# Decode logits of four sequences at once, in four column groups of the PE array, in a hybrid decoder step

### What does this kernel compute?

```python
def sparse_attend(q, iq, iw, q_pos, k_all, v_all, ik_all, k_pos, topk):
    ...
    _, idx = lax.top_k(score, topk)
    ...
    logits = jnp.einsum('btngd,btsnd->btngs', qg, kg) * HEAD_DIM ** -0.5
    p = jax.nn.softmax(logits, axis=-1)
    o = jnp.einsum('btngs,btsnd->btngd', p.astype(vg.dtype), vg)
...
mix = jnp.concatenate([rms_norm(out_a, lw['gn_lru_g']), rms_norm(out_b, lw['gn_att_g'])], axis=-1) @ lw['w_out']
x = x + g1[:, None, :] * mix
h2 = modulate(rms_norm(x, lw['ln2_g']), sh2, sc2)
ff = (jax.nn.silu(h2 @ lw['w_gate']) * (h2 @ lw['w_up'])) @ lw['w_down']
```

### What was edited?

The 8 sequences are handled in two rounds of four. In a round each sequence's product has 32 output columns of the PE array for itself: its queries are 32 columns wide, 16 of which are in use over the two rounds, and its rows lie at partitions 32q and up of PSUM. The keys of a round lie side by side in SBUF (`kbT`, now four sequences wide), and turned keys go to banks 4 and 5 or to banks 6 and 7. The softmax therefore has 128 rows, 64 of them in use, and the tables that spread the mask and gather the probabilities follow this layout. Of the squares of the attention group, GpSimd adds those of the first seven token tiles as soon as they are there, and DVE adds the last tile's. The order of the work on PE, ACT and DVE is changed, as is the split of a reload of the residual (`xT`), and which slot of the ring a sequence's pages take.

```diff
+DECODE_ORDER = (2, 3, 0, 1, 4, 5, 6, 7)
+DECODE_BANK = (4, 4, 6, 4, 6, 4, 4, 4)
+DECODE_AFTER = {1: 1, 3: 2, 4: 3, 5: 4, 6: 7, 7: 8}
...
-        kbT = [at(f"kbT{i}", [P, NKEY], RP + 39744 + 4160 * i) for i in range(2)]
+        kbT = at("kbT", [P, 4, NTOK], RP + 31552)
-        dlg = at("dlg", [64, NKEY], RP + 48064)
+        dlg = at("dlg", [P, NKEY], RP + 48064)
...
+        decode_rows = ident.rearrange("p (q n) -> p q n", q=4)[:, :, 0:16]
...
             sp.wait_ge(s_hd, NG)
-            sp.dma_start(xT[:, 0:3, :], spill[:, 0:3, :]).then_inc(s_spill, 16)
+            sp.dma_start(xT[:, 0:1, :], spill[:, 0:1, :]).then_inc(s_spill, 16)
             for b in range(2, 4):
                 pages(vpg, "cache_v", s_ivp[b // 2], b)
             for g in range(SLOTS, 6):
                 load_out(g)
-            sp.wait_ge(s_dlg, NB + 1)
+            sp.wait_ge(s_dlg, 3)
             sp.wait_ge(s_spill, 32)
-            sp.dma_start(xT[:, 3:5, :], spill[:, 3:5, :]).then_inc(s_spill, 16)
+            sp.dma_start(xT[:, 1:5, :], spill[:, 1:5, :]).then_inc(s_spill, 16)
...
+            earlier = [gsq[1][:, n, 0:(NTT - 1) * P] for n in range(LT)]
+            pool.wait_ge(s_gsq, LT + 2)
+            pool.tensor_tensor(earlier[0], earlier[0], earlier[1], ALU.add)
+            pool.wait_ge(s_gsq, 2 * LT)
+            pool.tensor_tensor(earlier[2], earlier[2], earlier[3], ALU.add)
+            pool.drain()
+            pool.tensor_tensor(earlier[0], earlier[0], earlier[2], ALU.add).then_inc(s_gse, 1)
...
-            def page_keys_out(b):
-                act.wait_ge(s_dkt, b + 1)
-                if b >= 2:
-                    act.wait_ge(s_dlg, b)
-                s = b % 2
-                nc.scalar.copy(kbT[s][:, 0:1024], ps[:, 4:6, :].rearrange("p b n -> p (b n)")).then_inc(s_dke, 1)
-                if b == 0:
+            def page_keys_out(n):
+                act.wait_ge(s_dkt, n + 1)
+                if n == 4:
+                    act.wait_ge(s_dlg, 2)
+                bank = DECODE_BANK[n]
+                nc.scalar.copy(kbT[:, DECODE_ORDER[n] % 4, 0:1024],
+                               ps[:, bank:bank + 2, :].rearrange("p b n -> p (b n)")).then_inc(s_dke, 1)
+
+            def new_keys_out(r):
+                if r == 0:
                     act.wait_ge(s_dqe, 2)
-                nc.scalar.copy(kbT[s][:, 1024:1025], knew[:, b:b + 1]).then_inc(s_dke, 1)
+                nc.scalar.copy(kbT[:, :, 1024:1025], knew[:, 4 * r:4 * r + 4].unsqueeze(2)).then_inc(s_dke, 1)
...
             page_keys_out(1)
             page_keys_out(2)
+            page_keys_out(3)
+            new_keys_out(0)
+            group_root(1)
             for n in range(LT):
                 mix_high(0, n)
-            page_keys_out(3)
-            group_root(1)
             page_keys_out(4)
-            for n in range(LT):
-                mix_high(1, n)
             high(U_OUT)
+            page_keys_out(5)
+            page_keys_out(6)
             act.wait_ge(s_gbc, 2)
             nc.scalar.copy(nr[1][:, 0:T], ps[:, 6:8, :].rearrange("p b n -> p (b n)"))
             nc.scalar.copy(nr[0][:, T:NTOK], ps[:, 3, 32:32 + NB])
             act.drain().then_inc(s_gr, 1)
-            page_keys_out(5)
+            page_keys_out(7)
+            new_keys_out(1)
+            for n in range(LT):
+                mix_high(1, n)
             high(U_OUT + 1)
-            page_keys_out(6)
-            for n in range(LT, LT + 2):
-                mix_high(0, n)
-            page_keys_out(7)
-            for n in range(LT + 2, KD):
+            for n in range(LT, KD):
                 mix_high(0, n)
             high(U_OUT + 2)
...
+                V.tensor_copy(knew[:], ps[:, 3, 32:40])
+                V.tensor_copy(decode_spread[:].rearrange("p (q j h) -> p q j h", q=4, j=4),
+                              ident[0:NB, 0:16].rearrange("p (j q) -> p q j", q=4).unsqueeze(3).to_broadcast([NB, 4, 4, NB])
+                              ).then_inc(s_dqe, 1)
+
+            def last_squares_added():
+                sq = gsq[1][:, :, (NTT - 1) * P:T]
+                dve.wait_ge(s_gsq, 2 * LT + 1)
+                V.tensor_tensor(sq[:, 0:2], sq[:, 0:2], sq[:, 2:4], ALU.add)
+                dve.drain()
+                V.tensor_tensor(sq[:, 0], sq[:, 0], sq[:, 1], ALU.add)
+                dve.drain().then_inc(s_gsm, 1)
...
-                dve.wait_ge(s_spill, 32 if n < 3 else 48 if n < 5 else 64)
+                dve.wait_ge(s_spill, 32 if n < 1 else 48 if n < 5 else 64)
...
-            squares_added(1, T)
+            last_squares_added()
...
-            for n in range(LT):
+            mix_low(0, 0)
+            group_diagonals(1)
+            for n in range(1, LT):
                 mix_low(0, n)
-            group_diagonals(1)
             mix_half(1, 0)
             dve.wait_ge(s_gr, 4)
             mix_half(0, 1)
-            dve.wait_ge(s_dlg, NB + 1)
-            V.tensor_copy(dlg[:, 0:1024], ps[0:64, 0:2, :].rearrange("p b n -> p (b n)"))
-            V.tensor_copy(dlg[:, 1024:1025], ps[0:64, 2, 0:1])
+            dve.wait_ge(s_dlg, 3)
+            V.tensor_copy(dlg[:, 0:1024], ps[:, 0:2, :].rearrange("p b n -> p (b n)"))
+            V.tensor_copy(dlg[:, 1024:1025], ps[:, 2, 0:1])
...
+                pe.wait_ge(s_dqe, 2)
                 for c, (n0, n) in enumerate(halves(NKEY)):
                     if c0 <= c < c1:
-                        ins = mm(ps[0:64, c, 0:n], consts[0:NB, C_E8:C_E8 + 64],
-                                 score[0:NB, S_DEC + n0:S_DEC + n0 + n], start=True, stop=False)
+                        ins = mm(ps[:, c, 0:n], decode_spread[:],
+                                 score[0:NB, S_DEC + n0:S_DEC + n0 + n], start=True, stop=False, skip_group_check=True)
                 if c1 == 3:
                     ins.then_inc(s_dlg, 1)
...
+                    if g == 1:
+                        pe.wait_ge(s_gse, 3)
...
-            def turned_pages(b):
-
+            def turned_pages(n):
+
+                if n in DECODE_AFTER:
+                    pe.wait_ge(s_dke, DECODE_AFTER[n])
                 for g in range(PG):
-                    ins = tr(ps[:, 4 + g // 4, (g % 4) * P:(g % 4 + 1) * P], kpg[b][:, g, :], ident)
+                    ins = tr(ps[:, DECODE_BANK[n] + g // 4, (g % 4) * P:(g % 4 + 1) * P],
+                             kpg[DECODE_ORDER[n]][:, g, :], ident)
                 ins.then_inc(s_dkt, 1)
 
-            def decode_logits(b):
-                pe.wait_ge(s_dke, 2 * (b + 1))
+            def decode_logits(r):
+                pe.wait_ge(s_dke, 5 * (r + 1))
                 for c, (n0, n) in enumerate(halves(NKEY)):
-                    ins = mm(ps[0:64, c, 0:n], qb[:].rearrange("p b k -> p (b k)")[:, 64 * b:64 * b + 64],
-                             kbT[b % 2][:, n0:n0 + n], start=False, stop=(b == NB - 1))
+                    for q in range(4):
+                        first = 72 * (4 * r + q) - 8 * r
+                        ins = mm(ps[32 * q:32 * q + 32, c, 0:n],
+                                 qb[:].rearrange("p b k -> p (b k)")[:, first:first + 32],
+                                 kbT[:, q, n0:n0 + n], start=False, stop=(r == 1), skip_group_check=True)
                 ins.then_inc(s_dlg, 1)
...
             group_roots(0)
-            for b in range(1, NB):
-                pe.wait_ge(s_dke, 2 * b)
-                turned_pages(b)
-                if b == 3:
-                    group_sums(1, 4, NTT)
-                decode_logits(b - 1)
-                if b == 1:
-                    pe.wait_ge(s_gr, 2)
-                    tr(ps[0:80, 3, 0:P], lasts[:], ident).then_inc(s_lt, 1)
-                if b == 2:
-                    group_sums(1, 0, 4)
-                if b == 4:
-                    group_roots(1)
-            decode_logits(NB - 1)
+            turned_pages(1)
+            pe.wait_ge(s_gr, 2)
+            tr(ps[0:80, 3, 0:P], lasts[:], ident).then_inc(s_lt, 1)
+            pe.wait_ge(s_hd, NG)
+            turned_pages(2)
+            turned_pages(3)
+            group_sums(1, 0, NTT)
+            turned_pages(4)
+            decode_logits(0)
+            turned_pages(5)
+            pe.wait_ge(s_dke, 6)
+            group_roots(1)
+            turned_pages(6)
+            turned_pages(7)
+            decode_logits(1)
...
-                tr(ps[:, 3, g * 64:(g + 1) * 64], dlg[:, g * P:(g + 1) * P], ident[0:64, 0:64])
-            mm(ps[0:NB, 4, 0:64], consts[0:64, C_E8T:C_E8T + NB], ddg[:], start=True, stop=True).then_inc(s_dpt, 1)
+                mm(ps[:, 3, g * 64:(g + 1) * 64], dlg[:, g * P:(g + 1) * P], decode_rows, start=True, stop=True)
+            mm(ps[0:NB, 4, 0:64], consts[:, C_E8T:C_E8T + NB], ddg[:], start=True, stop=True).then_inc(s_dpt, 1)
...
```

More of the change, by code:

```diff
@@ L265, in build @@
         pinv = sb("pinv", [P, NLG])
-        dsm = sb("dsm", [64, 8])
+        dsm = sb("dsm", [P, 8])
         iwc = sb("iwc", [32, 8])
@@ L370, in build @@
         attT = at("attT", [P, ALLT, LT, P], RP)
```

(54 more changed lines are left out.)

### What did one profiled run look like?

The page is one execution under the profiler, slowest core; times in us unless marked ns, Lnnn a source line. Parts: engine busy times, 40 slices in busy tenths (PEclk is TensorE's granted clock), DMA queues, the critical chain, the costliest instruction groups (busy, mean ns, idle before and its releaser), DMA issues.

```text
span 1303.6 us, 25268 instructions
## 1 busy us (share of the span) xinstructions
PE 1263.4 (97%) x9537; PEld 1159.3 (89%) x9537; DVE 857.0 (66%) x1586; ACT 670.5 (51%) x1151; POOL 733.3 (56%) x473
## 2 busy tenths in 40 slices
PE   6899999999899999999999999999999999999998
PEld 4677999877766766999999999999999999999998
DVE  5777889889678848677973454555545553644595
ACT  5557988967777776455342343433334336211115
POOL 0242457990152103456587787887878857765620
PEclk8899999999899999999999999999999999999999
DMA  9722106542101127655322243523534268999633
GB/s 347 281 70 74 50 6 213 173 143 82 46 21 30 46 74 228 191 158 146 106 98 66 99 167 133 186 101 130 185 134 170 78 248 311 328 334 347 242 129 131
DMA packets 127274, 198.86 MB, mean 153 GB/s; under 512 B 16839, under 2 KB 100111, under 8 KB 116656
## 3 DMA queue, kind: packets, MB, share of 16 engines
q1 hardware_dynamic: 127008, 193.01, 43.0%
q10 hardware_dynamic: 144, 4.23, 0.8%
HBM read 144.07 MB, written 53.18 MB: 151 GB/s over the span
## 4 chain that ended last, share of the span: by engine, by line
PE 70%; DVE 8%; ACT 5%; POOLq 5%; POOL 3%; DVEq 2%; issue 2%; SPq 2%; ACTq 1%; DMA 1%
PE ps L3508 30%; PE ps L3528 15%; PE ps L3192 2%; PE ps L3206 2%; PE ps L3372 2%; ACT junk L1354 2%; PE ps L3374 2%; PE ps L3373 2%; PE ps L3181 1%; POOLq L1076 1%; DMA ada_shift<-in_ada_w 1%; DVE junk L2073 1%; PE ps L3182 1%; DVEq L2623 1%; PE ps L3325 1%
## 5 line engine op out<-in xcount | busy, mean ns | idle before, releaser
L3528 PE MATMUL ps<-input,down_H 128*128 128x258 f32 x1120 | 180.7, 283 | 1.5 <-DVE acc L2771 1.5
L3528 PEld LDWEIGHTS ps<-input,down_H 128*128 128x128 f32 x1120 | 154.5, 190 | 2.1 <-issue 1.1
L3508 PE MATMUL ps<-comb,opH 128*128 128x258 f32 x960 | 154.4, 283 | 0.0
L1170 POOL TENSOR_TENSOR opL<-wsum,opH 128x512 fp32r<-128x512 f32 x80 | 123.7, 1556 | 36.1 <-ACT opH L1690 32.7
L1690 ACT CAST opH<-wsum 128x512 fp32r<-128x512 f32 x80 | 49.6, 621 | 168.0 <-PE ps L3508 109.6
L3508 PEld LDWEIGHTS ps<-comb,opH 128*128 128x128 f32 x960 | 132.7, 190 | 0.0
L3508 PE MATMUL ps<-h2H,opH 128*128 128x258 f32 x640 | 129.0, 283 | 0.3 <-DVE h2L L2628 0.3
L3508 PE MATMUL ps<-h2H,opL 128*128 128x258 f32 x640 | 129.0, 283 | 0.0
L3508 PE MATMUL ps<-h2L,opH 128*128 128x258 f32 x640 | 128.6, 282 | 0.0
L1013 POOL TENSOR_TENSOR wL<-wraw,wH 128x1024 fp32r<-128x1024 f32 x28 | 70.1, 2504 | 86.9 <-ACT wH L1347 86.7
L2771 DVE TENSOR_TENSOR acc<-ps,acc 128x516 f32<-128x516 f32 x112 | 76.6, 694 | 61.7 <-PE ps L3528 61.2
(11 more groups left out here) (528 smaller groups left out, 3532.1 us busy)
## 6 DMA issues: line engine op xcount, KB each, us to landing
down_inputs<-staged SPq DMA_DIRECT2D x35, 1032.0 KB, 4.9
input<-down_inputs SPq DMA_DIRECT2D x35, 1032.0 KB, 7.1
adb<-in_ada_w SPq DMA_DIRECT2D x8, 2048.0 KB, 8.5
wraw<-in_w_out SPq DMA_DIRECT2D x24, 512.0 KB, 4.5
raw<-in_w_gate SPq DMA_DIRECT2D x10, 1024.0 KB, 6.5
raw<-in_w_up SPq DMA_DIRECT2D x10, 1024.0 KB, 5.2
down_block<-in_w_down SPq DMA_DIRECT2D x5, 2048.0 KB, 11.0
x_feature_major<-x0T ACTq DMA_DIRECT2D x1, 4128.0 KB, 15.2
```

Source lines behind the costliest of these rows:

```text
L1170: pool.tensor_tensor(opL[g % OPS][:], operand(v, p), opH[g % OPS][:].bitcast(F32), ALU.subtract).then_inc(s_wL, 1)
L3508: ins = mm(ps[:, sum_bank(v, p) + h, 0:HC], weight[s][:, k, :], token[:, k, h * HC:(h + 1) * HC], start=begins, stop=ends, skip_group_chec ...
L3528: ins = mm(ps[:, 2 * m + h, 0:HC], weight[:, f, cc], tok[:, f, part, h * HC:(h + 1) * HC], start=(f == 0 and weight is hi and part == 0), ...
```

### How long did it take before?

| | before |
|---|---|
| time, median of 3 runs | 1308.49 us (1305.09 to 1309.48) |
| time of the profiled execution | 1305.35 us, span 1303.6 us |
| PE busy | 1263.4 us (97%) |
| DVE busy | 857.0 us (66%) |
| ACT busy | 670.5 us (51%) |
| POOL busy | 733.3 us (56%) |
| granted PE clock, mean | 0.987 of full speed |
| chain that ended last | PE 70%, DVE 8%, ACT 5%, POOL's queue 5% |

### What was expected?

The prediction took TensorE to bound the decode stretch: some 11 us less work there, not all coming back because of ScalarE's copies and VectorE's mixture, 5.5 us gained in all, so 1303.0 us, range 1297.5 to 1308.5.

### What happened to the run time?

Run time stayed within half a per cent, up by 0.27%.

The changed kernel took 1310.83 us (median of 12 executions, 1306.76 to 1315.57) against 1308.33 us of the kernel before (median of 12, 1305.09 to 1309.48); the ratio is 1.0027, with a 95% interval of 1.0017 to 1.0037. It is slower by 2.2 to 4.8 us, where 5.5 us of gain were forecast. The traced execution took 1306.76 us, the fastest of the twelve, so its trace shows the small end of the loss.

What follows compares the result with a forecast made beforehand.

Steps and rivals of the forecast that it cites:

- the size of what TensorE loses: Decode logits: eight sequences take 15.3 us, two rounds of four about 4, so TensorE loses some 11 us of work.
- the turning of the probabilities: Decode attention: the prediction said only that the transposes stay and gave no time for them.
- TensorE is the limit and time taken from it should reach the end: Decode stretch, 480.3 to 510.65 us: TensorE hardly waits, so time taken out should reach the end, though not all 11 us.
- VectorE's chain would end 1 to 4 us sooner: Mixture for the first output group: squares shed about 3 us, but low parts wait for later casts; 1 to 4 us sooner.
- the 3 us that moving the squares gives: Attention group's squares: VectorE sheds about 3 of its 3.7 us, three adds of about 1.23.
- fifth input tile: First output group: this tile comes 4 to 7 us sooner than TensorE used to reach it.
- The way to the other side: First output group waits for mixture, softmax and reload, GpSimd's adds slow VectorE; about 2 us lost, 1310.5 us; slower: chance 0.07.
- the reload of the residual: Behind the logits: the larger reload has several microseconds of slack; the opposing case has the first output group wait for it.

### Why was the prediction wrong?

The main cause: the 11 us of work that the change takes from TensorE were not 11 us of the way to the end. Beside TensorE runs a chain of ScalarE and VectorE (key copies, casts, mixture, softmax) that ended at almost the same time, and the change's order on ScalarE made it longer. VectorE stood idle for 6.72 us waiting for casts that ScalarE does behind the last key copies; TensorE then waited 3.04 us for VectorE, and the softmax began 31.34 us behind the first turned pages instead of 30.49. With ScalarE's order mended (the casts ahead of the last two key copies, the first weight's cast behind them, and the attention half cast ahead of the second weight) and the four column groups kept, that wait was gone, the softmax began 25.60 us behind the first turned pages, and the kernel took 1304.86 us, a ratio to the kernel before of 0.998 (0.9969 to 0.999) instead of 1.0027. In the traces the way to P times V was 4.8 us shorter (41.04 instead of 45.84 us). TensorE fell to half clock in both, which cost about 3 us of longer durations in each (an estimate from the same operations at full clock), so little of these 4.8 us can be the clock's. The two ratios are 6 us apart; the rest may be the granted clock's, whose mean was 0.984 instead of 0.981. Even so mended, the change gives 2.6 us and not the 5.5 that were forecast.

- **Right: the size of what TensorE loses.** The prediction scaled P times V, which works in four column groups already, to about 2 us for a round of four sequences. A round measured 1.96 us at full clock and 3.02 where the clock fell. TensorE's busy time fell by only 6.6 us, because parts of the rest ran at half clock and the turning of the probabilities grew. The Trainium skill, "TensorE: Matmul & The Clock Gate", Part 3 (Packing small matmuls — row/col tiling), says that small products addressed to different 32x32 tiles of the array run concurrently; the trace agrees, with twelve products of a round in 1.96 us where three took about 1.92.
- **Wrong: that TensorE is the limit and time taken from it should reach the end.** TensorE hardly waited between 480 and 511 us, but a busy engine is not the only limit if another chain ends at the same time. In the kernel before, VectorE waited for only 2.4 us between 486.3 and 510.8 us and ended the mixture at 509.6. With three quarters of the logits left out of the kernel before, some 10 us, and nothing else changed, the ratio was 1.000 (0.9987 to 1.0013); in its trace TensorE waited for ScalarE's key copies, and its first output group began only 1.7 us sooner (508.97 us instead of 510.65). The share of busy time named one limit; the second one hid right behind it.
- **Wrong: that VectorE's chain would end 1 to 4 us sooner.** The prediction saw that VectorE would wait for casts placed behind the last key copies, but put no figure from the rows to that wait, and let the 3 us that moving the squares gives outweigh it. The 3 us came (two adds of 0.43 and 0.29 us instead of three of about 1.23), but the wait was 6.72 us, and the mixture ended 2.5 us later than before, at 512.1 us. TensorE took its fifth input tile 2.2 us sooner than before (510.71 us instead of 512.87) where 4 to 7 were forecast, and lost that again to the half clock and to a wait of 0.76 us for the softmax. The wait for the casts was so long since the casts stand at the end of a chain that goes to and fro between ScalarE and TensorE (copy a page, turn the next into the bank that comes free), and since the cast of the first output weight, put ahead of page 5, brought a wait for that weight's load into this chain: 0.78 us in the trace of the changed kernel, 3.09 us with the casts alone moved and 3.47 us with TensorE's pauses filled. The load is issued by SP behind the loads of values, at 492.7 us in the kernel before and at 492.8 to 496.8 us in the changed one and its variants; in none of these traces does it come sooner for the work that TensorE has lost. Moving the casts alone ahead of the last two key copies, or the weight's cast alone behind the roots, left the ratio at 1.0021 and 1.0024: VectorE's waits of 2.91 and 5.24 us remained, and its next operations fell beside GpSimd and took 6.02 and 5.03 us instead of 1.97. Which part of the mended order gave how much was not taken apart further.
- **Missed: the turning of the probabilities.** Eight turns of 64 rows took 0.70 us; as eight products with 128 rows and a selecting matrix they take 2.00 us, and TensorE stands on the path there. That is 1.3 us which the forecast of 5.5 us did not have in its sum.
- **Missed: the granted clock.** TensorE kept full clock (2.4 GHz) in this stretch before. In the trace of the changed kernel it fell to half twice: at 491 to 494 us, after pauses of 0.31 to 0.65 us around the turned pages, and at 511 to 515, behind the wait of 3.04 us. The first round of logits so took 3.02 us instead of 1.96. The pauses alone do not say when the clock falls: with the same pauses of 0.31, 0.43 and 0.64 or 0.65 us the first round ran at full clock, in 1.97 us, in the traces of all three kernels with ScalarE's order moved. How much of the loss is the clock's is not settled. Filling part of the pauses with idle products moved the ratio from 1.0027 to 1.0017, about 1.3 us with intervals that overlap, and left two falls in. The share may be larger: the mean granted clock was 0.986 for the kernel before and 0.981 for the changed one, and among the changed kernel's own executions the time goes with it (1306.76 and 1308.44 us at 0.984, 1314.41 and 1315.57 us at 0.978 and 0.977).
- **The way to the other side**, which the prediction gave as the strongest against itself, was that the first output group waits for the mixture, the softmax and the reload of the residual, that GpSimd's adds slow VectorE, and that the kernel takes 1310.5 us. The waits for the mixture (3.04 us) and the softmax (0.76 us) came. The reload cost nothing that shows: from P times V to the end of the span the trace takes 778.3 us, and 778.8 before. GpSimd's adds were not it: with the squares added by VectorE again the kernel took 1311.24 us, a ratio of 1.0036 (1.0023 to 1.0049), no better. That 1310.5 lies so near the measured 1310.83 us is in part luck, since the dearer turning and the clock were not in it.

What stays open: in the traces the changed kernel is 1.3 us behind the kernel before at P times V, and the timing says 2.2 to 4.8 us. The traced execution took 1306.76 us at a mean granted clock of 0.984; the longest of the twelve took 1315.57 us, at 0.977, and where that one lost its clock was not traced. In the traces of the variants the losses lie ahead of the first turned pages, which begin between 480.2 and 484.0 us, and in the stretch itself; behind P times V every trace ran at a granted clock of 0.99 to 1.00 and took 778.2 to 779.1 us.

### What carries over to other kernels?

When the busiest engine is to lose work, leave that work out of the kernel before and time it first: if the time stays, look in its trace for another chain that ends at the same moment, and take the gain there; compare the granted clock of the executions too, since a lower one can hide a gain. Look in the timeline of each other engine for how much idle time it has in the same stretch; an engine that waits for 2 us in 24, as VectorE did here, is likely a second limit. A new order on an in-order engine is priced by what stands ahead of each item, a load's arrival too, and the item that another engine waits for goes first.

### What did the runs show of the hardware?

VectorE's operations with two operands in SBUF are held up beside GpSimd's: four low parts of 128x384 took 1.97 us alone and 6.02 and 5.03 us where GpSimd made low parts of weights; a small scaling of 128x64 took 0.26 us alone and 2.33 us beside one GpSimd operation that ran from 517.08 to 519.46 us. The Trainium skill, "SBUF — State Buffer", section "SBUF: two separate sides", says that the two engines share a pair of ports by an exclusive lock held for the whole instruction; the trace agrees, since the small scaling ended at 519.51 us, right behind the GpSimd operation.

The mean granted clock of TensorE differed between executions of one kernel: from 0.984 to 0.988 in 27 executions of the kernel before (mean 0.986), from 0.977 to 0.984 in 12 of the changed one (0.981), and from 0.981 to 0.987 in 11 with the mended order (0.984).
